# Memory's norm one query unit earlier, stick-breaking scores as three split products, and norm inputs split straight from x

## The edit

Three things are changed. The memory's splits and squares stand in steps 1 to 4 (ScalarE) and 2 to 5 (VectorE) of the query units, not 2 to 5 and 3 to 6. The scores' query and key, scaled in place in PSUM, are split into high and low parts by ScalarE and VectorE, and each score is three float32r products over 64 rows; before it was one product in full precision. In the residual updates ScalarE makes the norm input's high part from `x` with the gain as its scale, and VectorE the low part in one instruction; the scaled copy in `tmp` is gone. Two pairs of semaphores become one pair.

```diff
@@ TensorE, scores
...
+                def score(j0, j1):
+                    for term, (k, q) in enumerate(((0, 0), (1, 0), (0, 1))):
+                        for p, j in enumerate((j0, j1)):
+                            r = slice(64 * p, 64 * p + 64)
+                            mm(z(p, j), sk[r, k, j * P:(j + 1) * P], sq[r, q, j * P:S],
+                               start=term == 0 and (j < 2 or (p == 0 and j == 2)), stop=False, skip_group_check=True)
...
                     for j0, j1 in ((0, 0), (1, 1), (2, 3)):
-                        score(c, 0, j0)
-                        score(c, 1, j1)
+                        score(j0, j1)
...
-                    score(c, 0, 3)
-                    score(c, 1, 2)
+                    score(3, 2)
@@ ScalarE, residual update
                 for k in range(NCH):
                     for j in range(two):
                         ahead(name, 0, two * k + j, 1)
-                    if norm and k == NCH - 1:
-                        high_parts(f"{norm}_norm", a_hi, S, (k,))
+                    eng.wait_ge(sem("x_done"), xb + k + 1)
+                    if norm:
+                        act(a_hi[:, k, :], x[:, k, :], ACT.Copy, scale=vcol(norm, k)).then_inc(sem("hi_done"), 1)
                     squared(k)
-                    if norm and k < NCH - 1:
-                        high_parts(f"{norm}_norm", a_hi, S, (k,))
@@ ScalarE, stick-breaking
+                def query_high(c):
+                    eng.wait_ge(sem("s_scaled"), 2 * c + 1)
+                    act(sq[:, 0, :], bank[6][:, :], ACT.Copy).then_inc(sem("s_high"), 1)
+
+                def key_high(c):
+                    eng.wait_ge(sem("s_scaled"), 2 * c + 2)
+                    act(sk[:, 0, :], bank[7][:, :], ACT.Copy).then_inc(sem("s_high"), 1)
...
                     soft_exp(c, (3, 4))
                     turned(c)
+                    if more:
+                        query_high(c + 1)
                     soft_log(c, (3, 4))
...
                         ahead("sb_qkv", 0, 3 * c + 4, 4)
+                        key_high(c + 1)
                     weights(c, (2, 3, 4))
@@ ScalarE, memory
-                if t == 2:
+                if t == 1:
                     eng.wait_ge(sem("mem_in"), 16)
-                if t in (2, 3, 4, 5):
-                    for k in (2 * t - 4, 2 * t - 3):
+                if t in (1, 2, 3, 4):
+                    for k in (2 * t - 2, 2 * t - 1):
@@ VectorE, residual update
-                        wait("x_done", xb + k + 1)
-                        scaled(norm, k)
-                        low(norm, k, a_hi, a_lo)
+                        wait("hi_done", split_base[f"{norm}_norm"] + k + 1)
+                        eng.scalar_tensor_tensor(out=a_lo[:, k, :], in0=x[:, k, :], scalar=vcol(norm, k),
+                                                 in1=a_hi[:, k, :].bitcast(F32), op0=ALU.mult, op1=ALU.subtract)\
+                            .then_inc(sem("lo_done"), 1)
@@ VectorE, stick-breaking
                 def query(c):
                     wait("unit_done", u + 3 * c + 1)
-                    eng.scalar_tensor_tensor(out=sq[:, c % 2, :], in0=bank[6][:, :], scalar=HD ** -0.5, in1=rstd[:, :],
-                                             op0=ALU.mult, op1=ALU.mult).then_inc(sem("tile_taken"), 1)
+                    eng.scalar_tensor_tensor(out=bank[6][:, :], in0=bank[6][:, :], scalar=HD ** -0.5, in1=rstd[:, :],
+                                             op0=ALU.mult, op1=ALU.mult).then_inc(sem("s_scaled"), 1)
+
+                def query_low(c):
+                    wait("s_high", 2 * c + 1)
+                    eng.tensor_tensor(sq[:, 1, :], bank[6][:, :], sq[:, 0, :].bitcast(F32), ALU.subtract)\
+                        .then_inc(sem("tile_taken"), 1)
...
@@ VectorE, memory
-                if t in (3, 4, 5, 6):
-                    for k in (2 * t - 6, 2 * t - 5):
+                if t in (2, 3, 4, 5):
+                    for k in (2 * t - 4, 2 * t - 3):
...
-                if t == 6:
+                if t == 5:
                     wait("mem_added", NCH)
                     eng.sem_inc(sem("sqsum_done"), 1)
```

More of the change, by code:

```diff
@@ L224, in build @@
         with ExitStack() as ph:
-            sq, sk = (sb(n, [P, 2, S], F32, ph) for n in ("sq", "sk"))
+            sq, sk = (sb(n, [P, 2, S], F32R, ph) for n in ("sq", "sk"))
             sv = sb("sv", [P, 2, NTT, P], F32, ph)
@@ L609, in gate_raw @@
                 def gate_raw():
-                    eng.wait_ge(sem("wg_split"), 1)
+                    eng.wait_ge(sem("gate_w_split"), 1)
                     eng.wait_ge(sem("vcmp_done"), 2)
@@ L1065, in gate @@
                 def gate():
-                    eng.wait_ge(sem("wf_split"), 1)
+                    eng.wait_ge(sem("gate_w_split"), 2)
                     eng.wait_ge(sem("lo_done"), 2 + split_base["shared_norm"] + NCH)
@@ L1258, in squared @@
                 def squared(k):
-                    eng.wait_ge(sem("x_done"), xb + k + 1)
                     if k >= 2:
@@ L1422, in block_qkv @@
                 eng.wait_ge(sem("wg_in"), 16)
-                act(wg_hi[:, :], wg_raw[:, :], ACT.Copy).then_inc(sem("wg_hi_done"), 1)
+                act(wg_hi[:, :], wg_raw[:, :], ACT.Copy).then_inc(sem("gate_w_hi"), 1)
                 key_square()
@@ L1592, in stick_breaking @@
                 ahead("sb_qkv", 0, 1, 4)
+                query_high(0)
+                key_high(0)
                 for c in range(NCH):
@@ L1700, in ple @@
                     eng.wait_ge(sem("wf_in"), 16)
-                    act(wf_hi[:, :], wf_raw[:, :], ACT.Copy).then_inc(sem("wf_hi_done"), 1)
+                    act(wf_hi[:, :], wf_raw[:, :], ACT.Copy).then_inc(sem("gate_w_hi"), 1)
                 for c in range(NCH):
@@ L1832, in update @@
                     eng.tensor_tensor(sqsum[:, :], sqsum[:, :], squares[k % 2][:, :], ALU.add)                        .then_inc(sem("square_added"), 1)
+                if norm is not None:
+                    eng.sem_inc(sem("tmp_ready"), NCH)
                 wait("square_added", squares0[name] + NCH)
@@ L1933, in project, with small_rest @@
                     normed()
-            def small_rest(lo, full, hi, ready, done):
-                wait(ready, 1)
-                eng.tensor_tensor(lo[:, :], full[:, :], hi[:, :].bitcast(F32), ALU.subtract).then_inc(sem(done), 1)
+            def small_rest(lo, full, hi, count):
+                wait("gate_w_hi", count)
+                eng.tensor_tensor(lo[:, :], full[:, :], hi[:, :].bitcast(F32), ALU.subtract)\
+                    .then_inc(sem("gate_w_split"), 1)
             def block_qkv():
@@ L2008, in block_qkv @@
                 seen(0)
-                small_rest(wg_lo, wg_raw, wg_hi, "wg_hi_done", "wg_split")
+                small_rest(wg_lo, wg_raw, wg_hi, 1)
                 seen(1)
@@ L2230, in query, with key_low @@
                     wait("unit_done", u + 3 * c + 1)
-                    eng.scalar_tensor_tensor(out=sq[:, c % 2, :], in0=bank[6][:, :], scalar=HD ** -0.5, in1=rstd[:, :],
-                                             op0=ALU.mult, op1=ALU.mult).then_inc(sem("tile_taken"), 1)
+                    eng.scalar_tensor_tensor(out=bank[6][:, :], in0=bank[6][:, :], scalar=HD ** -0.5, in1=rstd[:, :],
[4 more added lines that the diff above has]
+                        .then_inc(sem("tile_taken"), 1)
                 def key(c):
                     wait("unit_done", u + 3 * c + 2)
-                    eng.tensor_tensor(sk[:, c % 2, :], bank[7][:, :], rstd[:, :], ALU.mult).then_inc(sem("tile_taken"), 1)
+                    eng.tensor_tensor(bank[7][:, :], bank[7][:, :], rstd[:, :], ALU.mult).then_inc(sem("s_scaled"), 1)
+                def key_low(c):
+                    wait("s_high", 2 * c + 2)
+                    eng.tensor_tensor(sk[:, 1, :], bank[7][:, :], sk[:, 0, :].bitcast(F32), ALU.subtract)\
+                        .then_inc(sem("tile_taken"), 1)
                 def value(c):
@@ L2270, in stick_breaking @@
                 key(0)
+                query_low(0)
+                key_low(0)
                 for c in range(NCH):
@@ L2279, in stick_breaking @@
                     soft_max(c, (3, 4))
+                    if more:
+                        query_low(c + 1)
                     soft_low(c, (3, 4), "s_soft1")
@@ L2282, in stick_breaking @@
                         key(c + 1)
+                        key_low(c + 1)
                     out(c)
@@ L2403, in ple @@
                     if n == 0 and c == 2:
-                        small_rest(wf_lo, wf_raw, wf_hi, "wf_hi_done", "wf_split")
+                        small_rest(wf_lo, wf_raw, wf_hi, 2)
                     wait("sigmoid_done", g + c + 1)
```

## The computation

```python
def rmsnorm(x, g):
    xf = x.astype(jnp.float32)
    y = xf * lax.rsqrt(jnp.mean(xf * xf, axis=-1, keepdims=True) + EPS)
    return (y * g.astype(jnp.float32)).astype(x.dtype)
...
    km, vm = jnp.split(rmsnorm(mem, mem_norm_g) @ w_mem_kv, 2, axis=-1)
...
    sm = jnp.einsum('bshd,bmhd->bhsm', qm, km) * MEM_HEAD_DIM ** -0.5
...
    def block(args):
        qb, i = args
        tpos = i * BLOCK_Q + jnp.arange(BLOCK_Q)
        z = jnp.einsum('bhqd,bhkd->bhqk', qb, k).astype(jnp.float32) * scale
        strict = kpos[None, :] < tpos[:, None]
        log_one_minus = jnp.where(strict, -jax.nn.softplus(z), 0.0)
        later = lax.cumsum(log_one_minus, axis=3, reverse=True) - log_one_minus
        w = jnp.where(strict, jnp.exp(jax.nn.log_sigmoid(z) + later), 0.0)
        return jnp.einsum('bhqk,bhkd->bhqd', w.astype(v.dtype), v)
```

## Where the time went without the edit

| | |
|---|---|
| median of 3 runs | 2858.64 us (2857.7 to 2858.81) |
| the profiled execution, its span | 2859.77 us, 2858.0 us |
| TensorE busy | 2823.6 us (99%) |
| VectorE, ScalarE, GpSimd busy | 1292.6, 1150.5, 1111.9 us (45%, 40%, 39%) |
| chain that ended last | TensorE 91%, VectorE 5%, ScalarE 2% |

### Its profile

The page is one execution under the profiler, slowest core; times in us unless marked ns, Lnnn a source line. Parts: engine busy times, 40 slices in busy tenths (PEclk is TensorE's granted clock), DMA queues, the critical chain, the costliest instruction groups (busy, mean ns, idle before and its releaser), DMA issues.

```text
span 2858.0 us, 33689 instructions
## 1 busy us (share of the span) xinstructions
PE 2823.6 (99%) x13518; PEld 2264.2 (79%) x13518; DVE 1292.6 (45%) x2065; ACT 1150.5 (40%) x1816; POOL 1111.9 (39%) x505
## 2 busy tenths in 40 slices
PE   9999999999998999999999999999999999999999
PEld 7888887777777888888887777888887677888887
DVE  5343254555554356334233435434337666433433
ACT  4223234555554544223235454332235565322223
POOL 4444443222134334444432224444443344444443
PEclk9999999999999999999999999999999999999999
DMA  4443242222223223233221112333322342332322
GB/s 161 152 142 126 86 150 74 72 78 85 78 82 104 82 82 96 96 96 110 94 78 59 52 45 96 96 98 115 102 85 81 115 111 100 96 96 96 114 93 81
DMA packets 83363, 275.53 MB, mean 96 GB/s; under 512 B 14183, under 2 KB 20583, under 8 KB 82568
## 3 DMA queue, kind: packets, MB, share of 16 engines
q1 hardware_dynamic: 73292, 257.10, 27.9%
q0 software_dynamic: 9440, 15.16, 1.5%
q10 hardware_dynamic: 476, 1.12, 0.1%
HBM read 271.13 MB, written 10.58 MB: 99 GB/s over the span
## 4 chain that ended last, share of the span: by engine, by line
PE 91%; DVE 5%; ACT 2%; issue 1%; DMA 1%; POOL 0%; SPq 0%; DVEq 0%; ACTq 0%
PE bank L452 19%; PE bank L454 19%; PE bank L453 19%; PE bank L684 7%; PE bank L688 7%; PE bank L686 7%; PE bank L711 2%; PE bank L943 2%; PE bank L752 1%; PE bank L738 1%; DVE tmp L1806 1%; PE bank L912 1%; PE bank L1081 1%; PE bank L973 1%; PE bank L1124 1%
## 5 line engine op out<-in xcount | busy, mean ns | idle before, releaser
L2474 POOL TENSOR_TENSOR w_lo<-raw,w_hi 128x1024 fp32r<-128x1024 f32 (+1 forms) x422 | 1074.7, 2550 | 1625.7 <-ACT w_hi L1229 1625.7
L1229 ACT ACTIVATE w_hi<-raw 128x1024 fp32r<-128x1024 f32 (+1 forms) x424 | 469.6, 1108 | 1234.0 <-PE bank L454 1044.2
L452 PE MATMUL bank<-a_hi,w_hi 128*128 128x512 f32 x1656 | 649.3, 392 | 1.5 <-DVE a_lo L1811 1.5
L454 PE MATMUL bank<-a_lo,w_hi 128*128 128x512 f32 x1656 | 644.5, 389 | 0.0
L453 PE MATMUL bank<-a_hi,w_lo 128*128 128x512 f32 x1656 | 644.4, 389 | 0.0
L452 PEld LDWEIGHTS bank<-a_hi,w_hi 128*128 128x128 f32 x1656 | 310.9, 188 | 68.7 <-issue 2.4
L453 PEld LDWEIGHTS bank<-a_hi,w_lo 128*128 128x128 f32 x1656 | 310.9, 188 | 66.4 <-issue 2.4
L454 PEld LDWEIGHTS bank<-a_lo,w_hi 128*128 128x128 f32 x1656 | 310.9, 188 | 64.6
L684 PE MATMUL bank<-a_hi,w_hi 128*128 128x512 f32 x808 | 326.0, 403 | 3.2 <-DVE a_lo L1847 2.4
L688 PE MATMUL bank<-a_lo,w_hi 128*128 128x512 f32 x808 | 319.8, 396 | 0.0
L686 PE MATMUL bank<-a_hi,w_lo 128*128 128x512 f32 x808 | 318.5, 394 | 0.0
(11 more groups left out here) (331 smaller groups left out, 3445.5 us busy)
## 6 DMA issues: line engine op xcount, KB each, us to landing
raw<-in_w SPq DMA_DIRECT2D x360, 512.0 KB, 3.5
raw<-in_w SPq DMA_DIRECT2D x64, 704.0 KB, 4.1
bias_rows<-bias_table POOLq DMA_DIRECT2D x4, 2048.0 KB, 30.1
strip<-bias_rows SPq DMA_DIRECT2D x16, 448.0 KB, 4.2
cw<-in_cw POOLq DMA_DIRECT2D x4, 1024.0 KB, 6.2
terms<-forget_cumsum SPq DMA_DIRECT2D x8, 512.0 KB, 8.2
terms<-forget_cumsum SPq DMA_DIRECT2D x8, 384.0 KB, 6.8
x<-in_x_t SPq DMA_DIRECT2D x4, 512.0 KB, 8.3
```

Source lines behind the costliest of these rows:

```text
L452: mm(dst, high[:, w], hi[:, kbase + b], start=start and b == 0, stop=False)
L454: last = mm(dst, high[:, w], lo[:, kbase + b], start=False, stop=stop and b == nk - 1)
L1229: act(w_hi[v % 3][:, 0:nk * P], raw[v % 5][:, 0:nk * P], ACT.Copy).then_inc(sem("w_hi_ready"), 1)
L2474: eng.tensor_tensor(w_lo[v % 5][:, 0:nk * P], raw[v % 5][:, 0:nk * P], w_hi[v % 3][:, 0:nk * P].bitcast(F32), ALU.subtract).then_inc(sem(" ...
```

## A guess before measuring

The prediction took TensorE to bound the kernel nearly everywhere and summed 2858.6 - 9.9 (memory's norm) - 4 (scores) - 1.5 (norm inputs) = 2843.2 us; it predicted 2843 us, range 2838 to 2849.

## Measured

Faster: a run takes 0.53% less time than it did.

The changed kernel takes 2843.98 us (median of 5 runs, 2842.85 to 2845.29) against 2858.81 us before (median of 5 runs as well, 2857.70 to 2859.26): a ratio of 0.9947, interval [0.9936, 0.9957], or 14.8 us less. The two profiled spans are 2858.0 and 2841.9 us.

A forecast was written before the change was run, and what follows sets the result against it.

The forecast's parts named there:

- memory's norm: At memory's norm: making memory's parts one step earlier in the query units was to give -9.9 us.
- The wait of 7.1 us at memory's mean: At line 459: TensorE's longest wait, 7.1 us, should vanish with memory's parts and squares made one step earlier.
- The half clock behind the wait: Behind the wait at line 459: granted clock back from 0.50, 14 matmuls in 2.97 not 5.80 us, another 2.8 us.
- Two heads' score products on opposite halves of the rows: In stick-breaking scores: the two heads' halves run together, six products taking 2.13 us, not 4.0 us.
- A score stage: In stick-breaking attention: about 2.2 us instead of 2.8 us, 0.6 us less in each of 8 stages, 4 us surviving.
- The pace: In the split scores: 0.212 us for 512 columns, so 1,408 columns in pairs take 3 x 0.58 = 1.75 us.
- the supposed loss: In the eight score stages: of 0.6 us each only 4 us in all survive, since VectorE's softplus chain is close.
- The query's and key's new high and low parts: In stick-breaking scores: the new high and low parts lie off the path; no size given.
- The norm inputs: At line 452: one VectorE pass less per chunk can only give back 1.5 us of waits, -1.5 us.
- The rival: In eight score stages: halves in turn (+3 us), new waits halving the clock (+2.8 us each), about 2870 us; slower 0.02.

## Review

### Why the prediction was right, and where a term was off

The forecast was 2843.2 us, within 2838 to 2849; 2843.98 us was measured. The main cause is memory's norm: with its splits alone put back one step, the kernel takes 2853.30 us, 9.3 of the 14.8 us gained.

1. The wait of 7.1 us at memory's mean was to vanish, since VectorE's last parts are made while unit 6 runs. Right. VectorE is done at about 868.2 us and the mean starts at 871.63 us; before, VectorE was done at about 879.1 us and the mean started at 879.18 us. The parts had been queued behind the end of the very unit at whose end TensorE needed them, and behind a pair of head norms.

2. The half clock behind the wait, 2.8 us, was to come back with it. Right. With memory's splits put back and the wait filled with seven matmuls on constants, the stretch behind it runs at 1.00 and not 0.50, and the kernel takes 2850.66 us, 2.6 us less than with the bare wait. The wait's price was 7.1 us of idleness plus this. A granted clock of 0.50 is the lower of the clock's two levels, 1.2 GHz, and 1.00 the higher, 2.4 GHz. The Trainium skill, "TensorE: Matmul & The Clock Gate", in the table "Why this matters for your kernels", advises against idle gaps between bursts of matmuls because the clock falls back to its lower level; the trace agrees, 0.50 after the 7.1 us wait.

3. Two heads' score products on opposite halves of the rows were to run side by side, as split products too. Right. With nine products of one head ahead of nine of the other the first 18 products of a stage take 2.85 us and not 1.76 us, and the kernel 2851.94 us. Without the pairing the three products would have cost more than the one in full precision (2.13 us for the same part). The Trainium skill, "TensorE: Matmul & The Clock Gate", in the table "Why this matters for your kernels", says that matmuls on distinct row groups run concurrently, with starts at most 4 ns apart. The trace agrees: in the changed kernel two such products of equal length start 0 to 4 ns apart.

4. A score stage was to take about 2.2 us, 0.6 us less, of which 4 us in all would survive because VectorE's softplus chain is close. The size was off, and the reason for the loss failed. A stage takes 2.32 us against 2.76 us before, 0.44 us less; 8 x 0.44 = 3.5 us, and the traces show 3.6 us between first and last score. No loss to softplus shows: TensorE's wait for its sums is 3.0 us before and 3.1 us after. VectorE had waited 0.57 us for a stage's first scores and now waits 0.20 us, so it followed. With the full-precision scores put back the kernel takes 2846.44 us, 2.5 us more (3.4 us by the profiled spans). The pace was read too fast: 0.212 us for 512 columns is 7.00 us divided by all 33 matmuls that touch the stretch, while from start to start they stand 0.227 us apart. As an estimate, 1,408 columns three times then give 1.87 us and not 1.75 us, which is as much as the stage was off. The pace and the supposed loss nearly cancelled in the sum, so that the term came near the 4 us forecast is in part luck.

5. The query's and key's new high and low parts were to lie off the path. Right: the wait for the softplus sums did not grow (3.0 us before, 3.1 us after), and TensorE's list shows no wait for them.

6. The norm inputs were to give back at most 1.5 us. This fits: with the residual updates put back as before the kernel takes 2845.09 us, 1.1 us more, and TensorE's two waits of 1.5 us in all are back, but the runs of the two kernels overlap. Of 56 chunks whose passes became shorter only two had been waited for.

7. The rival, halves in turn and new waits that halve the clock in each stage, did not come about: no new wait stands in TensorE's list, and the mean granted clock is 1.000 against 0.998 before.

The three parts, each undone alone, cost 9.3 + 2.5 + 1.1 = 12.9 us by the medians, against 14.8 us in all. The rest, 1.9 us, is not shown to belong to any of them; the runs of one kernel spread over 1 to 3 us. The profiled spans give 9.7 + 3.4 + 2.4 = 15.5 of 16.1 us, but 1.6 of the 2.4 us stand at the kernel's start, where the norm inputs' edit changed nothing.

### What to carry to other kernels

When an engine that is busy 99% of the time has one long wait, look at which step of the other engine's program ends it, and whether that step is queued behind the waiting engine's own last unit; one step earlier may cost nothing. Price such a wait with the slower matmuls that follow it: here 7.1 us of idleness cost 9.3 us. The split products over half the rows were cheap in pairs only (1.76 us for 18, against 2.85 us with most pairs broken), so keep the two halves' products near one another in the program.

### What the runs showed of the hardware that was not expected

TensorE did not hold to the program's order between the two halves of the rows. With three products of one head ahead of three of the other, the second head's first product started 7 ns behind the first head's first, passing two waiting ones, and the kernel's time was 2843.32 us, no more than with the two heads' products alternating (2843.98 us). In the changed kernel itself, where products of 256 and 128 columns alternate, the second of 128 starts ahead of the second of 256 in all eight stages. With nine ahead of nine the second head's first product passed three and no more, and the eight stages cost 8.0 us; why three, no run shows. The Trainium skill, "TensorE: Matmul & The Clock Gate", section "The mechanism", says of matmuls: "strict FIFO, no reordering". The records of these runs show otherwise for products on opposite halves of the rows, and the measurement decides.
